# Hybrid decoder layer on eight cores: first-level scores and values taken from the input planes, and the state input in three parts

## The chip, the cores and the metric

One Trainium2 chip, one program on its 8 cores, no traffic between them. The metric is the device time of the slowest core in microseconds. Each core computes the output of 64 of the 512 positions (one residue class modulo 8) and reads all weights itself, so each core has its own full stream from memory.

## The reference, cut to what matters

```python
h = rms_norm(x, norm_mix_pre)                       # x: 512 positions x 2048
q, k, v, u, gate_a, gate_s = split(h @ w_in)        # q, k, v: 12 heads x 128
for g, (window, dilation) in enumerate(((128, 1), (512, 4), (2048, 16))):
    o, l = dilated_window_attention(q[g], k[g], v[g], slopes[g], window, dilation)
attn = sum(softmax(l over g) * o)                   # one softmax over the keys of all three levels
attn_branch = attn @ w_attn_up
y = gelu(s5_ssm(u, ...))                            # diagonal state space model over positions
ssm_branch = (y @ w_glu_v) * sigmoid(y @ w_glu_g)
merged = sigmoid(gate_a) * attn_branch + sigmoid(gate_s) * ssm_branch
x = x + rms_norm(merged @ w_out)
x = x + rms_norm((silu(n @ w_ffn_gate) * (n @ w_ffn_up)) @ w_ffn_down)    # n = rms_norm(x)
```

"First level" is g = 0: each query looks back over 128 positions at dilation 1, and so needs keys of all residue classes. Levels 1 and 2 need keys of two classes and of one.

## The kernel before

**The stream.** Weights arrive as pieces of 1 MB (128 x 2048 float32, 512 output columns by 512 rows of the contraction). 16 pieces `wh` are *heavy*: their product is taken for all 512 positions. 228 pieces `w` are *own*: their product is taken for the core's 64 positions (`own_piece`, L566), or for 128 positions in the chunks K1 and V1 (L562). Four more 1 MB loads bring x.

**Heavy pieces.** A heavy group h is one heavy piece in four quarters (`heavy_quarter`, L528). Before its product a quarter of the weights is split on ScalarE (`split_hi`, L750) and VectorE (`split_lo`, L931) into a high and a low fp32r part; x was split the same way into `a_both` (64 KB of each partition). A quarter is 12 matmuls of 512 moving columns: high x high, high x low, low x high for each of four banks. Groups 0 to 7 give u, the state space input (two chunks of 512 columns, 4 groups each); 8 to 11 give the keys of level 0 (`k0_t`), 12 to 15 its values (`v0`).

**Order.** `unit_order()` writes the order of TensorE by hand: in group h, two quarters, some own pieces, two quarters, more own pieces. `OWN_IN_GROUP` says how many own pieces lie in each of the 16 groups (at most 7, 70 in all: the 60 pieces of the front chunks and the first 10 of the GLU). The other engines walk the same list of steps `s`. After four own pieces a chunk is evicted by ScalarE (L780) and folded by four small matmuls (`fold_chunk`, L589). `hop(x)` turns one of 8 batches of state tables (L605) and multiplies it with u (L615), in steps given by `hop_at`; `scan_part` runs the scan over positions on VectorE (L1140 to L1145 in `add_scaled`, L1158 to L1161 in `scan_added`) in two halves of 16 pairs. `ssm_outputs` (L640) follows, and its result y is needed by the first GLU piece (`M_GLU`). Attention starts at step `AT["p", M_FREE]`, after the last heavy group: scores (L660), softmax on VectorE and ScalarE, 12 transposes (L671), the products with the values (L685), and `at_st` for the pieces of `w_attn_up` (`M_UP`).

**Slots.** Pieces land in 1 MB slots (8 KB of each partition). While `a_both` is in use there are four slots for own pieces and two for heavy ones; the eight slots inside `a_both` and five more come free only as the last heavy groups end (`freed_by_heavy`). SyncE issues every load in the order `LOADS`, and waits for the slot of each (L431: for an own piece's predecessor). u goes out to memory on ScalarE's queue (`store_u`) and comes back on SyncE's (`load_u`, L457), twice.

Of the kernel before, what the change touches and what calls it, by code (L numbers as in the profile page):

```python
# [28 lines left out]
P = 128  # L29
# [16 lines left out]
KEYS = SEQ + 2 * OWN + OWN  # L46
# [19 lines left out]
FRONT_CHUNKS = 15  # L66
M_GLU = 4 * FRONT_CHUNKS
M_UP = M_GLU + 16
M_OUT = M_UP + 4
M_FFN = M_OUT + 16  # L70
M_DOWN = M_FFN + 8 * FFC
PIECES = M_DOWN + 4 * FFC
C_K1, C_V1, C_Q, C_K2, C_V2 = 8, 9, 10, 13, 14
C_GLU, C_UP, C_OUT = 15, 23, 27
# [7 lines left out]
M_FREE = sum(OWN_IN_GROUP)  # L82

# [5 lines left out]
def unit_order():  # L89

    order, m = [], 0
    for h, n in enumerate(OWN_IN_GROUP):
        for half in range(2):
            order += [("q", h, 2 * half), ("q", h, 2 * half + 1)]
            more = n - n // 2 if half else n // 2
            order += own_units(m, more)
            m += more
    return order + own_units(M_FREE, PIECES - M_FREE)

# [4 lines left out]

SQUARES_AT = (AT["q", 0, 3], AT["q", 1, 1], AT["q", 1, 3], AT["q", 2, 1])
# [3 lines left out]
BATCH_EVERY = 5  # L109
FIRST_HOPS = (AT["q", 5, 0], AT["q", 8, 3])  # L110
U_LOAD_AFTER = [sum(OWN_IN_GROUP[:4 * c + 4]) + 4 for c in range(2)]
# [3 lines left out]
def hop_at(s):  # L115


    for half, first in enumerate(FIRST_HOPS):
        batch, part = divmod(s - first, BATCH_EVERY)
        if 0 <= batch < HALF and part < 3:  # L120
            return 3 * (HALF * half + batch) + part
    return None


def chunk_of(m):

    if m < M_GLU:
        return m // 4, m % 4, 4
    if m < M_UP:
        return C_GLU + (m - M_GLU) // 2, (m - M_GLU) % 2, 2  # L130
    if m < M_OUT:
        return C_UP + m - M_UP, 0, 1
    if m < M_FFN:
        return C_OUT + (m - M_OUT) // 4, (m - M_OUT) % 4, 4
    if m < M_DOWN:
        return C_FFN + (m - M_FFN) // 4, (m - M_FFN) % 4, 4
    return C_DOWN + (m - M_DOWN) // FFC, (m - M_DOWN) % FFC, FFC


C_WIDE = C_UP  # L140


def ended_at(s):

    if 0 <= s < len(UNITS) and UNITS[s][0] == "p":
        n, k, of = chunk_of(UNITS[s][1])
        return n if k == of - 1 else None
    return None


def last_piece(n):
    return [m for m in range(PIECES) if chunk_of(m)[0] == n][-1]

# [12 lines left out]
DIL_KB = 120  # L166
A_KB = tuple(range(0, 64, 8))
# [3 lines left out]
DIL_SLOT, K_SLOT = RAW_KB.index(DIL_KB), RAW_KB.index(KEY_KB)  # L171


def freed_by_heavy(slot):

    kb = RAW_KB[slot]
    if kb in A_KB:
        return HEAVY - 4 + kb // 16
    return HEAVY - 2 + HEAVY_RAW_KB.index(kb) if kb in HEAVY_RAW_KB else HEAVY - 1


def own_slots():

    free_at = []
    for slot in range(len(RAW_KB)):
        if slot < OWN_RAW:
            free_at.append(slot - 10)
        elif slot == DIL_SLOT:
            free_at.append(AT["p", M_GLU - 1])
        elif slot == K_SLOT:  # L190
            free_at.append(AT["p", M_FREE] + 5)
        else:
            free_at.append(AT["q", freed_by_heavy(slot), 3])
    prev = {}
    found = []
    for m in range(PIECES):
        slot = min(range(len(RAW_KB)), key=lambda s: free_at[s])
        found.append((slot, prev.get(slot, -1)))
        free_at[slot] = AT["p", m]
        prev[slot] = m  # L200
    return found
# [5 lines left out]
def load_order():  # L207

    order = [("h", 0), ("x", 0), ("x", 1), ("h", 1), ("x", 2), ("x", 3)]
    m = 0  # L210
    for h in range(2, HEAVY + 1):
        n = OWN_IN_GROUP[h - 1]
        ahead = min(n, 3)
        order += own_units(m, ahead) + ([("h", h)] if h < HEAVY else []) + own_units(m + ahead, n - ahead)
        m += n
    return order + own_units(M_FREE, PIECES - M_FREE)


LOADS = load_order()
# [11 lines left out]
def loads_into(load):  # L231

    return sum(1 for x in LOADS[:LOADS.index(load) + 1] if slot_of(x) == slot_of(load) and x not in TILEWISE)
# [19 lines left out]
SCAN_PARTS = (LAG - 1) + LAG // 2 + 4  # L253
SCAN_AT = tuple(first + BATCH_EVERY * (HALF - 1) + 3 for first in FIRST_HOPS)
assert SCAN_AT[1] + SCAN_PARTS <= OUTPUT_HOP


def scan_at(s):

    for half, first in enumerate(SCAN_AT):  # L260
        if first <= s < first + SCAN_PARTS:
            return half, s - first
    return None
# [5 lines left out]
def build(nc, A, out):  # L269
    ctx = ExitStack()  # L270
    with ctx:
# [19 lines left out]
        def arrived(load, k=0):  # L291
# [4 lines left out]
        k0_t = at_kb("k0_t", 128, [P, HEADS, SEQ])  # L296
        v0 = at_kb("v0", 136, [P, SEQ // P, HEADS * P])
# [6 lines left out]
        bl = [at_kb(f"bl{i}", kb, [P, BP, 2, LAG, CH]) for i, kb in enumerate((152, 191.5))]  # L304
# [4 lines left out]
        c_raw = at_kb("c_raw", 164, [P, 2, PAIRS, CH])  # L309
# [3 lines left out]
        p_t = [at_kb(f"p_t{i}", kb, [P, 6, P]) for i, kb in enumerate((172, 155))]  # L313
# [15 lines left out]
        slopes = at_kb("slopes", 205, [P, 2 * GROUPS])  # L329
# [6 lines left out]

        dist = at_kb("dist", 144, [P, KEYS])
        sc = [at_kb(f"sc{i}", kb, [P, KEYS]) for i, kb in enumerate((147, 152))]
# [33 lines left out]
        u_ev, u_kept, k0_ev, v0_ev = sem("u_ev"), sem("u_kept"), sem("k0_ev"), sem("v0_ev")  # L372
        u_stored = [sem(f"u_stored{t}") for t in range(4)]
        u_in = [sem(f"u_in{c}") for c in range(2)]
# [6 lines left out]
        scores, neg_max, exped, normed, probs_t, probs_c, heads, at_made = (  # L381
            sem(n) for n in ("scores", "neg_max", "exped", "normed", "probs_t", "probs_c", "heads", "at_made"))
# [25 lines left out]
        def _(sp):  # L408
# [14 lines left out]

            def slot_is_free(load):
                kind, i = load
                if kind == "h" and i > 1:
                    sp.wait_ge(heavy_done, 4 * (i - 1))
                if kind == "p":
                    slot, prev = RAW_SLOTS[i]
                    if prev >= 0:  # L430
                        sp.wait_ge(piece_done, prev + 1)  # L431
                    elif slot < OWN_RAW:
                        x_is_used(slot)
                    elif slot == K_SLOT:
                        sp.wait_ge(heads, 2)
                    elif slot == DIL_SLOT:
                        sp.wait_ge(piece_done, M_GLU)
                    else:
                        sp.wait_ge(heavy_done, 4 * freed_by_heavy(slot) + 4)

            def source(load):
                kind, i = load
                return A["x_t"][:, 2048 * i:2048 * i + 2048] if kind == "x" else A["wh" if kind == "h" else "w"][i]
# [4 lines left out]

            def load_u(c):

                for t in range(4):
                    sp.wait_ge(u_stored[t], 16 * (c + 1))
                if c:
                    sp.wait_ge(w_made, HALF)
                for lag in range(LAG):
                    col = OWN * CLASSES.index(LAG - 1 - lag)
                    sp.dma_start(u_all[CH * lag:CH * lag + CH, :, :],  # L457
                                 u_d[512 * c:512 * c + 512, col:col + OWN].rearrange("(g i) n -> i g n", i=CH)
                                 ).then_inc(u_in[c], 16)
# [6 lines left out]
            for load in LOADS[2:]:  # L466
# [7 lines left out]
                for c in range(2):  # L474
                    if load == ("p", U_LOAD_AFTER[c]):
                        load_u(c)
# [3 lines left out]
                if load == ("p", 12):  # L480
                    sp.dma_start(c_raw[:], A["ssm_c"]).then_inc(c_in, 16)
                if load == ("p", M_FREE - 3):
                    sp.wait_ge(y_made, 1)
                    sp.dma_start(dist[:], A["dist"]).then_inc(late_in, 16)
                if load == ("p", M_OUT + 6):
                    sp.wait_ge(heads, 2)
# [7 lines left out]
        def _(pe):  # L494
            def heavy_quarter(h, k):

                c, q = h // 4, h % 4
                if h:
                    pe.wait_ge(lo_ready, 4 * h + k + 1)
                    if c == 0:  # L500
                        pe.wait_ge(x_lo, 4 * q + k + 1)
                wh, wl = (w[:, :].rearrange("p (k n) -> p k n", n=512) for w in (heavy_high, heavy_low[h % 2]))
                xh, xl = a_both[:, 4 * q + k, 0, :], a_both[:, 4 * q + k, 1, :]
                first, last = q == 0 and k == 0, q == 3 and k == 3
                if h == 0:
                    pe.wait_ge(hi_ready, k + 1)
                    pe.wait_ge(x_hi, k + 1)
                    for t in range(4):
                        nc.tensor.matmul(ps[:, t, :], wh[:, k, P * t:P * t + P], xh, start=first, stop=False)  # L509
                    pe.wait_ge(x_lo, k + 1)  # L510
                    for t in range(4):
                        nc.tensor.matmul(ps[:, t, :], wh[:, k, P * t:P * t + P], xl, start=False, stop=False)
                    pe.wait_ge(lo_ready, k + 1)
                    for t in range(4):
                        mm = nc.tensor.matmul(ps[:, t, :], wl[:, k, P * t:P * t + P], xh, start=False, stop=False)
# [931 lines left out]
```

## Time and profile before

| | |
|---|---|
| median of 3 runs | 900.26 us (898.29 to 915.05) |
| the profiled execution | 897.15 us |
| span of its slowest core (core 4) | 895.6 us |
| spans of the eight cores | 882.2 to 895.6 us |
| TensorE busy | 760.2 us, 85% |
| VectorE, ScalarE, GpSimd busy | 22%, 15%, 10% |
| moved by DMA | 267.58 MB, mean 299 GB/s |

The profile is of one execution on core 4, the slowest core. The span runs from the first instruction to the last; the time of the run is 1.5 us more. The page gives three rows in 40 equal slices of 22.4 us each: the busy share of TensorE in tenths, the clock that it was granted in tenths of full speed, and GB/s.

### The profile page before, as it was taken

The numbers are of one execution on the slowest core, as the hardware profiler recorded it, in microseconds if no ns is written. First come the engines' busy times: TensorE is split into PE (matmuls) and PEld (weight loads), VectorE is DVE, ScalarE is ACT, GpSimd is POOL, SyncE is SP. The second block draws the span as 40 slices with busy tenths as digits, with TensorE's granted clock in tenths as the row PEclk, the third lists the DMA queues.
The fourth block names the chain that finished last, engine by engine and source line by source line (L and its number), as shares of the span: only waits on it lengthen the run. The fifth ranks groups of instructions, "written<-read, shape, count | busy, mean of one in ns | idle before, by whom it ended". The sixth has DMA issues, their size and how long they took to land.

```text
span 895.6 us, 10477 instructions; the slowest of 8 cores (882.2 to 895.6 us)
## 1 busy us (share of the span) xinstructions
PE 760.2 (85%) x3692; PEld 387.3 (43%) x3692; DVE 198.1 (22%) x458; ACT 136.5 (15%) x225; POOL 91.6 (10%) x104
## 2 busy tenths in 40 slices
PE   6999999998999968999999799777677776676674
PEld 5555656555565535665544333222222222222121
DVE  4444210188313883112011400000000000000001
ACT  6431111200112011213211111000000000000001
POOL 0058233500322000000000200000000000000000
PEclk9888888898999998999799799999999999999998
DMA  8967998587988995799999999999999999999993
GB/s 247 326 209 247 301 280 276 188 285 248 251 275 268 294 331 163 203 320 341 342 340 333 338 347 335 337 344 342 337 341 341 344 335 340 343 341 335 340 340 101
DMA packets 48818, 267.58 MB, mean 299 GB/s; under 512 B 13824, under 2 KB 14336, under 8 KB 17408
## 3 DMA queue, kind: packets, MB, share of 16 engines
q1 hardware_dynamic: 47616, 264.81, 90.8%
q10 hardware_dynamic: 1152, 2.10, 0.6%
q8 instruction: 32, 0.52, 0.2%
q14 instruction: 18, 0.15, 0.0%
HBM read 264.26 MB, written 2.62 MB: 298 GB/s over the span
## 4 chain that ended last, share of the span: by engine, by line
PE 52%; DMA 20%; SPq 19%; DVE 5%; issue 2%; ACT 1%; DVEq 0%; ACTq 0%
PE ps L566 20%; PE ps L528 18%; DMA raw<-w 18%; SPq L473 18%; PE ps L589 4%; PE ps L562 3%; DMA raw<-wh 2%; SPq L446 1%; PE ps L615 1%; PE ps L605 1%; DVE s_t L1145 1%; PE ps L695 1%; PE ps L685 1%; PE ps L509 1%; PE ps L625 1%
## 5 line engine op out<-in xcount | busy, mean ns | idle before, releaser
L566 PE MATMUL ps<-raw,h_st 128*64 128x512 f32 x704 | 169.5, 611 | 59.1 <-DMA raw<-w 53.1
L528 PE MATMUL ps<-a_both,heavy_high 128*128 128x512 f32 x352 | 122.1, 430 | 0.0
L566 PE MATMUL ps<-raw,f_st 128*64 128x512 f32 x352 | 85.8, 601 | 41.5 <-DMA raw<-w 41.2
L566 PEld LDWEIGHTS ps<-raw,h_st 128*64 128x64 f32 x704 | 50.6, 139 | 160.1 <-issue 159.3
L566 PE MATMUL ps<-raw,h_dil 128*64 128x512 f32 x416 | 106.4, 652 | 0.0
L528 PEld LDWEIGHTS ps<-a_both,heavy_high 128*128 128x128 f32 x352 | 70.8, 208 | 27.4 <-issue 14.6
L589 PEld LDWEIGHTS ps<-fold,ev 128*128 128x128 f32 x432 | 55.4, 199 | 44.6 <-issue 44.0
L931 DVE TENSOR_TENSOR heavy_low<-raw,heavy_high 128x512 fp32r<-128x512 f32 x64 | 46.5, 741 | 125.4 <-ACT heavy_high L750 123.5
L528 PE MATMUL ps<-a_both,heavy_low 128*128 128x512 f32 x176 | 73.6, 418 | 0.0
L566 PEld LDWEIGHTS ps<-raw,f_st 128*64 128x64 f32 x352 | 25.1, 136 | 96.8 <-issue 96.6
L589 PE MATMUL ps<-fold,ev 128*128 128x64 f32 x432 | 61.6, 288 | 6.0 <-ACT ev L780 6.0
L1016 DVE TENSOR_TENSOR f_st<-ps,act_t 128x256 f32<-128x256 f32 x11 | 4.7, 425 | 233.3 <-PE ps L589 233.3
L566 PEld LDWEIGHTS ps<-raw,h_dil 128*64 128x64 f32 x416 | 28.7, 146 | 54.7 <-issue 54.4
L528 PE MATMUL ps<-heavy_high,a_both 128*128 128x512 f32 x128 | 44.0, 411 | 8.3 <-DVE k_t L960 8.3
L750 ACT ACTIVATE heavy_high<-raw 128x512 fp32r<-128x512 f32 x64 | 38.4, 624 | 53.7 <-PE ps L528 28.5
L780 ACT ACTIVATE ev<-ps,rstd 128x512 f32<-128x512 f32 x22 | 15.1, 688 | 183.6 <-PE ps L566 182.2
L1336 POOL TENSOR_TENSOR og<-og,rs_n 128x320 f32<-128x320 f32 x1 | 1.2, 1237 | 387.5 <-DVE rs_n L1119 387.5
L528 PEld LDWEIGHTS ps<-a_both,heavy_low 128*128 128x128 f32 x176 | 36.5, 207 | 7.9
L780 ACT ACTIVATE ev<-ps 128x512 f32<-128x512 f32 x20 | 12.0, 600 | 182.5 <-PE ps L566 182.5
L1007 DVE TENSOR_TENSOR og<-ps,gains 128x256 f32<-128x256 f32 x8 | 3.4, 425 | 161.6 <-ACT sq L799 161.6
L528 PEld LDWEIGHTS ps<-heavy_high,a_both 128*128 128x128 f32 x128 | 24.9, 194 | 20.2 <-issue 14.8
L1308 POOL TENSOR_TENSOR bl<-ptmp 128x512 f32<-128x512 f32 x16 | 20.4, 1274 | 121.8 <-PE ps L605 120.2
(183 smaller groups left out, 602.1 us busy)
## 6 DMA issues: line engine op xcount, KB each, us to landing
raw<-w SPq DMA_DIRECT2D x227, 1024.0 KB, 28.6
raw<-wh SPq DMA_DIRECT2D x15, 1024.0 KB, 10.8
raw<-x_t SPq DMA_DIRECT2D x3, 1024.0 KB, 13.1
u_d<-u_st ACTq DMA_DIRECT2D x8, 256.0 KB, 10.6
u_all<-u_d SPq DMA_DIRECT2D x16, 128.0 KB, 7.4
raw<-wh SPq DMA_DIRECT2D x4, 256.0 KB, 7.3
raw<-x_t SPq DMA_DIRECT2D x4, 256.0 KB, 7.3
raw<-w SPq DMA_DIRECT2D x4, 256.0 KB, 26.3
```

Of the source, the lines that this page charges most:

```text
L446: sp.dma_start(raw[slot_of(load)][:, tile_cols(k)], source(load)[:, tile_cols(k)]).then_inc(tile_in[load][k], 16)
L473: sp.dma_start(raw[slot][:, :], source(load)).then_inc(raw_in[slot], 16)
L509: nc.tensor.matmul(ps[:, t, :], wh[:, k, P * t:P * t + P], xh, start=first, stop=False)
L528: mm = nc.tensor.matmul(ps[:, t, :], st, mv, start=first and i == 0, stop=last and i == 2)
L562: mm = nc.tensor.matmul(o, h_dil[:, 4 * j + k, :], w[:, k, :], start=first and k == 0, stop=last and k == 3)
L566: mm = nc.tensor.matmul(o[rows, :], own(4 * j + k), w[:, k, :], start=first and k < 2, stop=last and k >= 2)
L589: mm = nc.tensor.matmul(t_bank(n)[:, OWN * i:OWN * i + OWN], src[:, P * i:P * i + P], fold[:, :], start=True, stop=True)
L605: mm = nc.tensor.transpose(ps[:, 7, P * e:P * e + P], bl[b % 2][:, e, part, :, :].rearrange("p s c -> p (s c)"), ident[:, :])
L750: nc.scalar.activation(heavy_high[:, cols], raw[slot_of(("h", h))][:, cols], ACT.Copy).then_inc(hi_ready, 1)
L780: nc.scalar.activation(dst, ps[:, 4 + n % 2, :], ACT.Copy, scale=scale).then_inc(ev_done, 1)
L931: tt(heavy_low[h % 2][:, cols], raw[slot_of(("h", h))][:, cols], heavy_high[:, cols].bitcast(F32), ALU.subtract).then_inc(lo_ready, 1)
L1308: tt(bl[b % 2][:, :, ri, :, :], t0, t1, op).then_inc(bl_ready, 1)
```

## The change

- **Keys of level 0 are not computed.** Four heavy groups and their splits go. Instead the core's 64 queries of four heads are multiplied with the transposed key weights (`key_states`: 8 matmuls of 64 columns in float32 per call, 8 calls), split into `g_hi` and `g_lo` by ScalarE and VectorE, and multiplied with the planes of `a_both` (`key_scores`: 12 matmuls of 256 or 384 columns in fp32r per call, 8 calls; the moving operand is read in runs of 16 elements). The queries are cut into two halves of 32, and each half sees only the blocks of 128 keys that can lie in its window: 2 and 3 of the 4.
- **Values of level 0 are not computed.** Four more heavy groups go. The probabilities are multiplied with x by token, loaded anew as four 1 MB pieces (`token_sums`: 8 float32 matmuls of 128 or 256 columns per call, 640 columns for each 128 rows of x, 8 calls), copied out by ScalarE with the gain, and multiplied with the value weights (chunk `C_VO`: 4 own pieces, 16 matmuls of 128 columns each). The fold of that chunk adds levels 1 and 2.
- **The state input in three parts**: u as 512, 256 and 256 columns (heavy groups 0 to 3, 4 and 5, 6 and 7), loads of u in three, scans of 16, 8 and 8 pairs.
- **Order.** 8 heavy groups with 0, 2, 3, 7, 9, 10, 11 and 10 own pieces; then `key_states` and `key_scores` interleaved; then two chunks, token sums with `C_VO`, GLU. Softmax runs in two halves beside the two chunks. The gate chunks of attention come last of the front chunks.
- **Queues.** Heavy pieces and the loads of u and c move from SyncE's to ScalarE's queue. Slots inside `a_both` come free one by one with each `key_scores`.
- 16 heavy and 228 own pieces become 8 heavy, 232 own or key pieces and 4 of tokens by count of the lists; `dist` grows from 352 to 512 KB.

```diff
-HEAVY = 16
-OWN_IN_GROUP = (0, 2, 3, 6, 5, 5, 6, 6, 7, 7, 7, 6, 3, 3, 2, 2)
+U_HEAVY = ((0, 4), (4, 2), (6, 2))
+HEAVY = 8
+OWN_IN_GROUP = (0, 2, 3, 7, 9, 10, 11, 10)
...
+    order += [("g", 0, 0), ("g", 0, 1)]
+    for i in range(8):
+        order += [("s", i // 2, i % 2)] + ([("g", (i + 2) // 2, i % 2)] if i < 6 else [])
+    order += own_units(M_KEY + 4, M_TOKEN - M_KEY - 4)
+    order += [("x", 0, 0), ("x", 0, 1)]
+    for j in range(4):
+        order += ([("x", j + 1, 0)] if j < 3 else []) + own_units(M["own", C_VO, j], 1)
+        order += [("x", j + 1, 1)] if j < 3 else []
+    return order + own_units(M_GLU, PIECES - M_GLU)
...
+            def key_states(j, i):
...
+                    for head in range(HEADS):
+                        mm = nc.tensor.matmul(o[:, :, head, :], w[:, head, P * (2 * i + a):P * (2 * i + a) + P],
+                                              q_t[:, head, :], start=True, stop=True)
+            def key_scores(j, i):
+                pe.wait_ge(g_low, 2 * j + i + 1)
...
+                        for r, (st, mv) in enumerate(((hi, planes[0]), (hi, planes[1]), (lo, planes[0]))):
+                            mm = nc.tensor.matmul(ps[:, 2 + x, 0:KEY_COLS[x]], st, mv[:, blocks, :, :],
+                                                  start=kt == 0 and r == 0, stop=kt == KT - 1 and r == 2)
+            def token_sums(j, i):
...
+                    nc.tensor.matmul(ps[:, i, at:at + 256], x[:, 1, cols], p0_t[:, 1:3, :], start=a == 0,
+                                     stop=False)
...
+SCAN_PAIRS = ((0, 16), (16, 8), (24, 8))
+SCAN_EVERY = (2, 1, 1)
...
+            def load_heavy(h):
+                slot = slot_of(("h", h))
+                act.dma_start(raw[slot][:, :], A["wh"][h]).then_inc(raw_in[slot], 16)
```

## Rows read from the trace of the kernel before

**Rows 1.** Page, granted clock and GB/s by slice of 22.4 us
```profile
PEclk9888888898999998999799799999999999999998
...
GB/s 247 326 209 247 301 280 276 188 285 248 251 275 268 294 331 163 203 320 341 342 340 333 338 347 335 337 344 342 337 341 341 344 335 340 343 341 335 340 340 101
```
**Rows 2.** Windows, core 4: stretch, length, busy engines, then clock, DMA share, GB/s
```profile
66.40:180.00 113.60, 113.60 (x568) 67.82 (x567) 21.99 (x27) 21.52 (x38) 53.58 (x61) 0.81 0.86 258
...
0.00:313.00 313.00, 301.99 (x1436) 181.86 (x1438) 127.88 (x303) 72.41 (x116) 84.42 (x100) 0.89 0.87 264
313.00:410.00 97.00, 87.40 (x504) 55.29 (x502) 34.74 (x86) 17.48 (x28) 0.00 (x0) 0.96 0.81 260
410.00:881.00 471.00, 366.97 (x1736) 147.83 (x1732) 31.09 (x64) 44.10 (x78) 4.92 (x2) 0.97 0.99 338
881.00:895.60 14.60, 3.83 (x20) 2.32 (x20) 4.34 (x7) 2.52 (x4) 2.22 (x2) 0.71 0.10 36
...
409.30:497.50 88.20, 82.25 (x430) 41.98 (x428) 17.11 (x39) 19.36 (x36) 0.48 (x1) 0.92 1.00 338
```
**Rows 3.** Windows 60 to 185 us: cores 0, 3 and 4
```profile
60.00:185.00 125.00, 125.00 (x617) 74.57 (x616) 28.79 (x43) 22.93 (x41) 58.42 (x76) 0.82 0.84 252
...
60.00:185.00 125.00, 118.86 (x662) 72.34 (x660) 39.74 (x70) 24.31 (x43) 59.20 (x76) 0.99 0.96 285
...
60.00:185.00 125.00, 125.00 (x617) 74.52 (x616) 28.54 (x43) 22.67 (x40) 58.54 (x76) 0.82 0.83 255
```
**Rows 4.** Waits: who waited for whom, us, times, longest
```profile
PE ps L566 <- DMA raw<-w: 94.3, 90, 2.3
...
PE ps L528 <- DVE k_t L960: 8.3, 1, 8.3
...
SPq L431 <- PE ps L566: 311.9, 85, 21.6
```
**Rows 5.** Chain in order of time: start, us, what
```profile
86.81 6.46 PE ps L566 x24
93.27 6.52 PE ps L528 x24
...
129.12 1.07 PE ps L615 x32
...
147.71 1.22 PE ps L589 x8
...
234.52 3.44 PE ps L562 x8
...
292.31 5.69 PE ps L528 x24
298.00 5.33 PE ps L566 x24
...
491.47 1.09 PE ps L589 x8
```
**Rows 6.** Groups by line and shape: count | busy us, mean ns | idle before
```profile
L931 DVE TENSOR_TENSOR heavy_low<-raw,heavy_high 128x512 fp32r<-128x512 f32 x64 | 46.5, 741 | 125.4 <-ACT heavy_high L750 123.5 <-DVE s_t L1145 1.4 <-DVE s_t L1161 0.4
...
L605 PE MATMUL ps<-ident,bl 128*128 128x128 f32 x64 | 10.6, 291 | 0.0
...
L1140 DVE TENSOR_TENSOR scan_t<-lam,s_t 128x256 f32<-128x256 f32 x14 | 9.0, 642 | 1.0 <-DVE s_t L1037 0.3
...
L1158 DVE TENSOR_TENSOR scan_t<-lam,s_t 128x196 f32<-128x196 f32 x16 | 7.9, 494 | 1.4
...
L1140 DVE TENSOR_TENSOR scan_t<-lam,s_t 128x32 f32<-128x32 f32 x14 | 3.0, 212 | 0.9
...
L640 PE MATMUL ps<-s_t,c_blk 128*32 128x64 f32 x128 | 2.4, 222 | 1.3 <-issue 1.3
```
**Rows 7.** DMA issues, stores of u: engine, count, KB each, median us to landing
```profile
u_d<-u_st ACTq DMA_DIRECT2D x8, 256.0 KB, 10.6
```
**Rows 8.** Timeline of SyncE's queue, the first load of u
```profile
222.00 8.35 SPq L457 DMA_DIRECT2D u_all<-u_d  x8
```

More of the change, by code:

```diff
@@ L166 @@
 DIL_KB = 120
+DIST_KB, G_KB = HEAVY_RAW_KB
 A_KB = tuple(range(0, 64, 8))
@@ L204 @@
 RAW_SLOTS = own_slots()
[L207 to L219, printed above, removed]
+LOADS = [("h", 0), ("x", 0), ("x", 1), ("h", 1), ("x", 2), ("x", 3)] + own_units(0, PIECES)
 TILEWISE = (("h", 0), ("x", 0), ("p", PIECES - 1))
@@ L231, in loads_into @@
 def loads_into(load):
-    return sum(1 for x in LOADS[:LOADS.index(load) + 1] if slot_of(x) == slot_of(load) and x not in TILEWISE)
+    kind, i = load
+    if kind == "h":
+        return i // 2 + (i % 2)
+    heavies = sum(1 for h in range(1, HEAVY) if OWN_RAW + h % 2 == slot_of(load))
+    return heavies + sum(1 for x in LOADS[:LOADS.index(load) + 1]
+                         if x[0] != "h" and slot_of(x) == slot_of(load) and x not in TILEWISE)
 def split_step(h, k):
@@ L505, in heavy_quarter @@
[L505 to L515, printed above, removed]
+                if 0 < h < 4:
+                    pe.wait_ge(x_lo, 4 * h + k + 1)
@@ new lines, in heavy_quarter @@
+                for a in range(2):
+                    kt = 8 * (h % 2) + 2 * k + a
+                    xh, xl = a_both[:, kt, 0, :], a_both[:, kt, 1, :]
+                    for t in range(2):
+                        if kt == 0:
+                            pe.wait_ge(u_ev, bank + t + 1)
+                        cols = slice(512 * k + 256 * a + P * t, 512 * k + 256 * a + P * t + P)
+                        for i, (st, mv) in enumerate(((high, xh), (high, xl), (low, xh))):
+                            mm = nc.tensor.matmul(ps[:, bank + t, :], st[:, cols], mv, start=kt == 0 and i == 0,
+                                                  stop=kt == KT - 1 and i == 2)
@@ L563, in own_piece @@
                                               stop=last and k == 3)
+                    elif n == C_VO:
+                        for head in range(HEADS):
+                            cols = slice(P * head, P * head + P)
+                            mm = nc.tensor.matmul(o[rows, cols], px[:, j % 2, k, head, :], w[:, k, cols],
+                                                  start=first and k < 2 and head == 0,
+                                                  stop=last and k >= 2 and head == HEADS - 1)
                     else:
-                        rows = slice(OWN * (k % 2), OWN * (k % 2) + OWN)
                         mm = nc.tensor.matmul(o[rows, :], own(4 * j + k), w[:, k, :], start=first and k < 2,
```

682 lines of the change are left out of this document (399 added, 283 removed).

## The prediction

> **What bounds the kernel now.** I read the page's slices first. The clock and GB/s rows show two regimes: up to slice 17 the rate wanders between 163 and 331 GB/s, from slice 19 to the end it stands near 340 [rows 1]. Windows put numbers on it: 264 GB/s up to 313 us, 260 up to 410 us, 338 from 410 to 881 us with the DMA engines 0.99 busy, and 14.6 us of tail [rows 2]. The sum closes: 82.6 + 25.2 + 159.2 + 0.5 = 267.6 MB, the page's total. So the second half is the memory stream, and TensorE only waits for pieces there, 94.3 us in 90 short waits [rows 4]. The first half is TensorE: from 66.4 to 180 us it is busy for 113.6 of 113.6 us, at a granted clock of 0.81 of full speed [rows 2], while SyncE waits 311.9 us for own pieces to be consumed [rows 4]. Four slots cannot run ahead of it.
>
> Hence the rule by which I count: end = the moment from which the stream runs without a stop + bytes left / 0.338 MB per us + 14.6 us. Work taken from TensorE in the front gains only what it lets the stream move sooner; work taken after 410 us gains nothing; each MB added costs 3.1 us.
>
> **Bytes.** The heavy pieces fall from 16 to 8, the rest grows from 228 to 240 (4 key, 4 value, 4 token): 4 MB, or 4.2 million bytes, more, and 0.16 MB for the distances. The total becomes 272.0 MB, a cost of 13 us.
>
> **TensorE, step by step.** Units: a quarter takes 6.52 / 2 = 3.26 us at the clock of 0.81 and 5.69 / 2 = 2.85 us at full speed; an own piece 6.46 / 3 = 2.15 and 5.33 / 3 = 1.78 us; a K1 or V1 piece 3.44 for its 4 x 512 columns in float32; a fold 1.22 and 1.09; u times table 1.07 [rows 5]; four transposes 10.6 / 16 = 0.66 [rows 6], so a batch of hops is 2.4 us, 2.3 at full speed. Nothing changes up to the fourth heavy group, which began at 66.4 us.
> - Groups 3 to 5: 12 quarters 39.1, 26 own pieces 55.9, 6 folds 7.3, 4 batches 9.6: 111.9 us, to 178 us. I keep the low clock for as long as it lasted before, to 180 us [rows 2].
> - Groups 6 and 7: 8 quarters 22.8, 8 wide pieces 27.5, 13 own 23.1, 5 folds 5.5, 2 batches 4.6: 83.5 us. The last group has 11 MB of pieces besides distances and part of u in 33 us of TensorE, more than 0.338 MB per us brings, so 3 us of wait on data: to 265 us.
> - Eight `key_states`: a call is 8 float32 matmuls of 64 columns, twice a fold, 2.2 us: 17.4 us. Eight `key_scores`: 96 fp32r matmuls of 256 or 384 columns. No row has this shape. A matmul of the smallest moving size seen costs 1.09 / 8 = 0.136 us and one of 512 columns 5.69 / 24 = 0.237 [rows 5], so 13 to 23 us; by columns I take 0.13 and 0.18, 15 us. Two batches 4.6. Together 37 us.
> - Splitting there is hidden only if VectorE is free. It isn't: the second scan (8 pairs) is laid over steps 80 to 92. One half of 16 pairs costs 14 calls of six instructions and 16 of `scan_added`; a large instruction takes 0.64 us, the same for 32 elements 0.21, and a `scan_added` one 0.49 [rows 6]. A full half is about 41 us; 8 pairs lie between 20 and 41, and since the floor of 0.2 us stays I take 29 us. Of it 21 us and five low splits of 0.74 us [rows 6] stand against 19 us of TensorE in the same steps: TensorE waits some 7 us for `g_low`. Behind that wait stand the rest of the scores and the freeing of `a_both`. Stage end: 265 + 44 = 309 us.
> - To the first GLU piece: scores of levels 1 and 2 (2), 8 own pieces and 2 folds (16.4), softmax late by 2, nine transposes 1.5, token sums 10,240 float32 columns at 3.44 / 2048 us each = 17.2, `C_VO` between 1.78 and 3.44 a piece, since its four heads follow one another in one half of the array: 3 each, 12; outputs of the state space 2.4 + 1.3 [rows 5, 6]. 55 us: 364 us. Before, the heavy groups ended at 409.3 us with ten GLU pieces done inside them and attention still to come [rows 2]; ten GLU pieces and their five folds take 23 us, so the new order is there at 387 us, attention done.
>
> Gone without gain of its own: the value evictions, `attention_out`, the larger low splits on VectorE; all lay beside or inside what is counted. Gone for real: 32 quarters at about 2.85, 91 us of TensorE; come in: 17 + 15 + 17 + 12, 61 us, so 30 us less of work. The waits differ little: 7 + 3 + 2 us here, 8.3 us and some small ones there.
>
> **Queues.** Heavy pieces go to ScalarE's queue, so SyncE no longer waits for two kinds of slot in turn. The eight issues of a u load take 8.35 us of the issuing queue [rows 8], and ScalarE would be stopped for it, after a store that needs 10.6 us to land [rows 7]. Behind it stand evictions and high splits. For the first two loads 7 steps of 2 to 3 us lie between store and load, and the next eviction is two steps on: nothing. The third lies among the `key_states`, where the next high split is due within 8 us: 0 to 8 us, which I hold to be inside the 7 us counted.
>
> **The stream.** By 309 us all of x (4), heavy (8) and the first 67 of the list have landed: four key pieces and the eight slots of `a_both` come free one by one from about 272 us, so 12 pieces run after the 52nd and key ones. 79 x 1.0486 = 82.8 MB, u out and back 4.2, constants 1.1: 88.1 MB, against 81.6 MB before at 309 us. From there the stream has 15 slots, 46 us of lead. It needs the slots of the last token and value pieces at about 365 us, when TensorE leaves them: 2 us lost. End: 309 + (272.0 - 88.1) / 0.338 = 544 + 2 + 14.6 = 870 us of span; plus 1.5 us outside the span 871.5; this execution stood 3.1 us below the median of its runs, so 875 us for the median. As a check from the other end: the kernel before had 25.2 MB in the 97 us from 313 to 410, the stream would have moved 32.8; it gains there 22 us, and 6.5 MB of lead is 19 us, less 13 for the extra bytes: 28 us.
>
> **Rivals.**
> 1. *The low clock stays.* Over 60 to 185 us the clock was 0.82 on cores 0 and 4 and 0.99 on core 3, in the same code, with 617 and 662 matmul records [rows 3]. If it lasts through the scores, groups 6 and 7 cost 14% more (but are partly bound by data), +8, the rest up to the GLU +9: 892 us. For it: before, it ended in the ninth slice [rows 1] while TensorE was as busy as ever, so no row ties its end to a cause. Against: it did end, and the order up to there is much the same. 0.15.
>  The Trainium skill, "TensorE: Matmul & The Clock Gate", Part 1, says that a peak-current limiter takes the whole die to 13/16 of the clock once three of its cores run dense matmuls and holds it while the load lasts. By that rule 892 us would be right; the trace has the 0.81, but core 3 is on the die of core 0 (cores 0 to 3), and the load outlasts it.
> 2. *The chain to the GLU is late.* VectorE has third scan and softmax in turn; ScalarE copies the probabilities and token sums. From 370 us each us of delay is one of the end: 15 slots are full. At 20 us of delay past that point 892 us: 0.15. For it the 8.3 us wait on VectorE where a scan lay over evictions [rows 4].
> 3. *Slower.* The planes are read in runs of 16; if that or the form drops fp32r to the float32 rate, 30,720 columns at 3.44 / 2048 cost 51.6 us, not 15: +37, 912 us, slower than before. It decides from 25 us on, `key_scores` calls of 5 us. Against: the runs are contiguous within a plane's class, and a quarter reads the same bytes. 0.07.
>  The Trainium skill, "SBUF — State Buffer", on cachelines of 16 bytes, has no penalty for runs of four float32 or more. It stands against this rival, no row shows it.
> 4. *Front at full clock,* as core 3: 16 us less of 112, of which the stream can use most: 857 us. 0.11.
>
> The forecast itself 0.52, its own range 864 to 886.
>
> **How the numbers follow.** 2% is about what a measurement of this kernel tells from no change: 882 and 918 us. Faster: 0.43 of the forecast, 0.11 of rival 4, 0.03 of rival 2 (a short delay): 0.57. Same: 0.09 of the forecast, 0.15 of rival 1, 0.08 of rival 2, half of rival 3: 0.36. Slower: the upper half of rival 3 and a delay of over 45 us in rival 2: 0.07. The range takes in the forecast, rival 1 and most of 2 and 4, and leaves out rival 3 and the far ends: 852 to 903.
>
> **What would show it.** Right: first GLU piece (the product with `y_st`) near 364 us; GB/s near 340 from slice 14 or 15 on; `key_scores` calls of about 1.9 us; waits of the scores on `g_lo` of some 7 us; DMA total 272 MB. Wrong: a slice below 300 GB/s after 320 us (rival 2 if TensorE waits for VectorE or ScalarE there), `key_scores` calls over 4 us (3), a clock of 0.81 in slices 9 to 14 (1), or a last group starved of data for more than 3 us because four slots and two queues share one stream.

## The result, and the profile after

| | before | after |
|---|---|---|
| median of 12 runs | 898.03 us (896.88 to 915.05) | 904.63 us (901.27 to 917.46) |
| ratio after / before | | 1.0071, 95% interval 1.0047 to 1.0094 |
| span of the profiled execution, core 4 | 895.6 us | 902.6 us |
| spans of the eight cores | 882.2 to 895.6 us | 889.1 to 902.6 us |
| moved by DMA | 267.58 MB | 271.94 MB |

875 us was forecast, in a range of 852 to 903. The change costs 0.7% where the forecast had a gain of 2.8% (875 beside the 900.26 us of the kernel before). Some executions run in a slower state, with one die at a lower clock; all ratios are taken without them. The page of the profile after, beside [rows 1]:

```profile
PE 748.2 (83%) x3769; PEld 377.2 (42%) x3769; DVE 189.2 (21%) x522; ACT 126.8 (14%) x214; POOL 90.7 (10%) x104
...
PEclk9888867899999688999999788888889999999997
...
GB/s 247 313 200 254 298 210 222 264 261 308 157 270 321 271 241 320 339 340 345 320 343 346 339 335 325 341 347 341 337 340 341 334 344 331 341 342 343 338 337 105
DMA packets 49523, 271.94 MB, mean 301 GB/s; under 512 B 14016, under 2 KB 14528, under 8 KB 17600
...
SPq L512 30%; PE ps L614 20%; DMA raw<-w 9%; ACTq L923 7%; PE ps L567 5%; PE ps L690 4%; PE ps L554 3%; DMA raw<-wh 2%; PE ps L605 2%; DMA raw<-x_t 1%; PE ps L632 1%; PE ps L610 1%; PE ps L648 1%; PE ps L709 1%; PE ps L719 1%
```

The bytes are as counted and TensorE is busy for 12 us less (760.2 before). The rate stands near 340 only from slice 17 (361 us) on. In the chain that ended last stands a line nobody expected there: L923, the issue of `u_all<-u_d` on ScalarE's queue, with 7% of the span. Windows of the same core, beside [rows 2]:

```profile
66.40:180.00 113.60, 99.25 (x476) 56.40 (x475) 17.00 (x21) 15.10 (x27) 48.76 (x63) 0.77 0.82 251
...
309.00:350.00 41.00, 35.91 (x288) 29.23 (x288) 25.92 (x89) 7.70 (x13) 2.32 (x2) 0.84 0.75 242
...
0.00:309.00 309.00, 267.69 (x1248) 155.76 (x1248) 110.41 (x284) 61.55 (x96) 77.53 (x95) 0.85 0.83 260
...
350.00:885.00 535.00, 438.14 (x2201) 188.31 (x2201) 48.47 (x142) 55.04 (x101) 8.63 (x6) 0.92 1.00 338
100.00:140.00 40.00, 25.65 (x93) 14.36 (x91) 1.99 (x3) 3.01 (x6) 0.00 (x0) 0.68 0.73 208
```

From 66.4 to 180 us TensorE was busy all of the time before; now it idles 14.4 us, all of it between 100 and 140 us. At 309 us 80.3 MB have moved, not 88.1. From 350 us on nothing is lost: 338 GB/s with the DMA engines full. Now ScalarE's timeline in two of the three places where a u load is issued:

```profile
101.93 0.62 ACT L837 ACTIVATE heavy_high<-raw 128x512 fp32r<-128x512 f32 x1
102.02 27.53 ACTq L923 DMA_DIRECT2D u_all<-u_d  x8
129.71 0.69 ACT L867 ACTIVATE ev<-ps,rstd_c 128x512 f32<-128x512 f32 x1 [27.16 <-issue]
...
293.35 18.26 ACTq L923 DMA_DIRECT2D u_all<-u_d  x8
311.72 1.08 ACT L938 ACTIVATE g_hi<-ps 128x512 fp32r<-128x512 f32 x2 [17.89 <-issue]
```

Eight issues hold ScalarE for 27.5 us and for 18.3; the second load, at 203.0 us, holds it for 21.5. (The eight parts of the first load have 128 KB each, those of the other two 64 KB.) The 8.35 us of [rows 8] are the price that the forecast took over. That row is labelled the first load of u, but it is the second, at 222 us. The first in the kernel before, of the same size, took half as long again on the same queue:

```profile
103.13 12.34 SPq L457 DMA_DIRECT2D u_all<-u_d  x8
```

TensorE's timeline in the changed kernel shows who waits for the eviction and the split behind them:

```profile
130.76 1.94 PE L690 MATMUL ps<-fold,ev 128*128 128x64 f32 x8 [13.68 <-ACT ev L867]
225.66 1.09 PE L686 MATMUL ps<-ident,ev 128*128 128x128 f32 x4 [5.77 <-ACT ev L867]
313.25 0.77 PE L648 MATMUL ps<-a_both,g_hi 128*128 128x256 f32 x2 [12.97 <-DVE g_lo L1105]
```

That is 32.4 us of wait on core 4. The third is put down to VectorE, but `g_lo` is only made from `g_hi`, which came out of ScalarE at 311.7 us. A stopped TensorE frees no slot, the four slots fill, and the stream stops as well.

The other cores show that a held ScalarE is only part of it. For the first load all eight wait 10.0 to 13.7 us for an eviction. For the third, core 4 and two more wait 11.6 to 13.0 us for the scores' operands; the other five issue the eight parts in 4.3 to 7.9 us and then wait 9.0 to 10.5 us for u itself, which lands late. Core 0:

```profile
290.38 6.37 ACTq L923 DMA_DIRECT2D u_all<-u_d  x8
317.61 1.98 PE L719 MATMUL ps<-u_all,gt 128*64 128x64 f32 x32 [9.96 <-DMA u_all<-u_d]
```

Its eighth part landed 23.1 us after its issue, the other seven after 6.7 to 9.7. So small rows on ScalarE's queue beside the stream come late either way: the issue waits, or the data do.

The price of an issue is not even: the chain in order of time gives each of the first eight.

```profile
102.02 0.33 ACTq L923
102.38 1.17 ACTq L923
103.58 5.70 ACTq L923
109.31 13.04 ACTq L923
122.39 0.69 ACTq L923
123.10 3.23 ACTq L923
126.35 1.52 ACTq L923
127.91 1.65 ACTq L923
```

The first goes in 0.33 us, the third and fourth take 5.7 and 13.0. The waits cost more than their length: behind the two long ones, the granted clock is at half of full speed (1.2 GHz) for some 7 us. Windows of the 13.7 us wait and of what follows it, and of what follows the 13.0 us wait:

```profile
117.00:130.70 13.70, 0.08 (x1) 0.00 (x0) 0.00 (x0) 0.69 (x1) 0.00 (x0) 0.59 0.88 242
130.80:138.00 7.20, 7.20 (x22) 5.58 (x24) 0.69 (x1) 0.90 (x2) 0.00 (x0) 0.51 0.07 11
313.20:320.00 6.80, 6.75 (x29) 6.78 (x30) 5.17 (x32) 0.00 (x0) 0.00 (x0) 0.50 0.40 116
```

The second row also shows the stream at 11 GB/s: all slots were full. While ScalarE was held, the last pieces that SyncE had issued, up to 114 us, were under way:

```profile
96.75 17.38 SPq L512 DMA_DIRECT2D raw<-w  x5
```

Each of these issues takes 0.33 us, and from 114.1 to 140.3 us SyncE issues nothing. ScalarE's fourth issue nevertheless lasts until 122.4 us. So that issue was not waiting for one of SyncE's; what was still going on were the transfers of the pieces, the last of which landed at 129.8 us.

### The profile page after: what moved, and what is told of

Read it like the earlier page. It is cut to its first block, busy times and chain, and to the rows that moved or that the text cites. A ratio compares the mean times of both kernels' runs of the same rounds, so it can differ in the third digit from the quotient of the medians.

```text
span 902.6 us, 10671 instructions; the slowest of 8 cores (889.1 to 902.6 us)
## 1 busy us (share of the span) xinstructions
PE 748.2 (83%) x3769; PEld 377.2 (42%) x3769; DVE 189.2 (21%) x522; ACT 126.8 (14%) x214; POOL 90.7 (10%) x104
## 2 busy tenths in 40 slices
DMA packets 49523, 271.94 MB, mean 301 GB/s; under 512 B 14016, under 2 KB 14528, under 8 KB 17600
## 4 chain that ended last, share of the span: by engine, by line
PE 43%; SPq 31%; DMA 12%; ACTq 8%; DVE 3%; issue 2%; ACT 2%; DVEq 0%
SPq L512 30%; PE ps L614 20%; DMA raw<-w 9%; ACTq L923 7%; PE ps L567 5%; PE ps L690 4%; PE ps L554 3%; DMA raw<-wh 2%; PE ps L605 2%; DMA raw<-x_t 1%; PE ps L632 1%; PE ps L610 1%; PE ps L648 1%; PE ps L709 1%; PE ps L719 1%
## 5 line engine op out<-in xcount | busy, mean ns | idle before, releaser
L614 PE MATMUL ps<-raw,h_st 128*64 128x512 f32 x704 | 189.6, 675 | 43.8 <-DMA raw<-w 37.7
L614 PE MATMUL ps<-raw,h_dil 128*64 128x512 f32 x416 | 110.2, 670 | 3.0 <-DMA raw<-w 3.0
L690 PE MATMUL ps<-fold,ev 128*128 128x64 f32 x440 | 65.9, 296 | 21.9 <-ACT ev L867 21.9
L567 PE MATMUL ps<-a_both,heavy_high 128*128 128x512 f32 x128 | 46.6, 449 | 0.0
L1071 DVE TENSOR_TENSOR heavy_low<-raw,heavy_high 128x512 fp32r<-128x512 f32 x32 | 24.0, 772 | 87.3 <-ACT heavy_high L837 86.6
L867 ACT ACTIVATE ev<-ps 128x512 f32<-128x512 f32 x21 | 12.5, 597 | 186.6 <-PE ps L614 182.1
L554 PE MATMUL ps<-a_both,heavy_high 128*128 128x512 f32 x96 | 34.6, 446 | 1.5 <-DVE heavy_low L1071 1.5
L567 PEld LDWEIGHTS ps<-a_both,heavy_high 128*128 128x128 f32 x128 | 26.7, 217 | 10.1 <-issue 5.1
L614 PE MATMUL ps<-raw,y_st 128*64 128x512 f32 x128 | 29.8, 599 | 0.0
L614 PE MATMUL ps<-raw,m_st 128*64 128x512 f32 x128 | 29.2, 598 | 0.0
L605 PE MATMUL ps<-raw,h_dil 128*128 128x512 f32 x64 | 28.7, 597 | 0.0
L567 PE MATMUL ps<-a_both,heavy_low 128*128 128x512 f32 x64 | 27.6, 432 | 0.0
## 6 DMA issues: line engine op xcount, KB each, us to landing
raw<-wh SPq DMA_DIRECT2D x1, 1024.0 KB, 10.6
```

Of the source, the lines that this page charges most:

```text
L554: mm = nc.tensor.matmul(ps[:, t, :], st[:, cols[t]], mv, start=False, stop=last and i == 2)
L567: mm = nc.tensor.matmul(ps[:, bank + t, :], st[:, cols], mv, start=kt == 0 and i == 0, stop=kt == KT - 1 and i == 2)
L605: mm = nc.tensor.matmul(o, h_dil[:, 4 * j + k, :], w[:, k, :], start=first and k == 0, stop=last and k == 3)
L614: mm = nc.tensor.matmul(o[rows, :], own(4 * j + k), w[:, k, :], start=first and k < 2, stop=last and k >= 2)
L690: mm = nc.tensor.matmul(o, src[:, P * i:P * i + P], fold[:, :], start=True, stop=n != C_VO)
L867: nc.scalar.activation(dst, ps[:, 4 + n % 2, :], ACT.Copy, scale=scale).then_inc(ev_done, 1)
```

## The experiments

The experiments ran on three chips, and "the kernel before" has a median of its own on each: 897.1, 884.3 and 894.6 us. Across chips only ratios are compared.

### First chip: who issues the loads of u

**The u loads on SyncE.** The changed kernel, with `load_u` taken from ScalarE's steps and put into SyncE's list, behind piece m:

```diff
+                for c, m in enumerate((15, 35, M_KEY + 4)):
+                    if load == ("p", m):
+                        load_u(c)
...
-                    if s == U_LOAD_AT[c]:
-                        load_u(c)
```

> The changed kernel with one thing moved: the three loads of u are issued by SyncE (behind its 16th, 36th and 57th listed piece), not by ScalarE. Theory A (ScalarE is held: its three sets of eight issues took 27.5, 21.5 and 18.3 us, against 8.35 us on SyncE before, and TensorE stood idle behind evictions and high splits): TensorE's idle time in 100 to 140 us falls from 14 us to under 3, the wait of the scores on g_lo of 13 us to under 6, the first product with y_st comes at 355 to 370 us instead of 397, and the time is 870 to 885 us. Theory B (the new order and the extra work are slow by themselves: scans beside the splits, four slots, small groups): the wait only moves to the stream, the time stays within 1% of 904.

Measured: 876.06 us (874.45 to 877.49), ratio to before 0.9773 (0.9749 to 0.9796); span 872.9 us on core 2, cores 863.5 to 872.9. The first product with `y_st` comes at 366.7 us (400.6 in the changed kernel; the 397 of the expectation is the end of a wait just ahead of it). Its windows:

```profile
66.40:180.00 113.60, 109.05 (x546) 60.79 (x544) 22.98 (x33) 18.39 (x32) 55.98 (x68) 0.79 0.90 271
...
309.00:350.00 41.00, 36.92 (x244) 25.04 (x241) 26.22 (x107) 11.83 (x26) 6.07 (x5) 0.92 1.00 342
...
0.00:309.00 309.00, 289.00 (x1504) 176.32 (x1506) 129.27 (x354) 67.36 (x106) 77.66 (x95) 0.90 0.88 276
350.00:857.00 507.00, 388.25 (x1997) 159.94 (x1997) 27.73 (x55) 45.26 (x78) 4.92 (x2) 0.98 1.00 339
...
100.00:140.00 40.00, 35.45 (x163) 17.60 (x163) 3.37 (x5) 5.42 (x10) 7.20 (x6) 0.76 1.04 281
```

Up to 350 us it moves 85.3 + 14.0 = 99.3 MB where the changed kernel moves 80.3 + 9.9 = 90.2. 9.1 MB at 0.338 MB per us are 27 us; the spans differ by 29.7. The waits of 13.7, 5.8 and 13.0 us are gone; what is left in their places is one wait for data, beside the first load (with it TensorE idles 4.6 us from 100 to 140 us, where under 3 were expected):

```profile
102.84 14.23 SPq L511 DMA_DIRECT2D u_all<-u_d  x8
...
115.39 3.68 PE L632 MATMUL ps<-raw,h_dil 128*64 128x512 f32 x8 [4.55 <-DMA raw<-w]
```

One edit of placement thus gives the forecast time. Against the changed kernel's own ratio, measured apart from this, it is 0.9773 / 1.0071 = 0.970.

**The kernel before, with its u loads on ScalarE.** The same placement without the rest of the change (`load_u(c)` nine steps after the last quarter of each chunk of u, on ScalarE).

> The kernel before with one thing moved: its two loads of u are issued by ScalarE, seven steps behind the stores, as in the changed kernel. Theory A: each set of eight issues takes over 20 us, evictions behind it are late, TensorE idles 10 us or more at each of the two, and the time grows by 10 to 25 us, to 908 to 923. Theory B: within 0.5% of the kernel before.

Measured: 921.74 us (910.04 to 932.77), ratio 1.0241 (1.0162 to 1.0321). The time is the one that theory A gave, its steps are not: the issues take 13.2 and 9.7 us, not over 20, and on the slowest core no eviction is waited for behind them (on core 5 one is, for 5.9 us). TensorE waits 6.98 us for u itself there, behind the first load, and on seven of the eight cores 5.7 to 10.5 us. (A wait of 3.85 us for an eviction, at 219 us on the slowest core, lies ahead of the second load, and five cores of the kernel before have it too, with 3.0 to 4.0 us.) The old order suffers from the placement too, through the late landing. The granted clock up to 313 us is 0.84 here against 0.89 before [rows 2], so not all of the 2.4% is the placement's, and no share is given.

**The u loads on GpSimd.**

> The changed kernel with the three loads of u issued by GpSimd between its state tables. Theory A: what matters is that ScalarE is free, whichever queue carries the loads: 870 to 890 us, unless the small rows land so late that the hops wait for them, which would show as waits of the products with u_all. Theory B: within 1% of 904.

Measured: 877.79 us (876.26 to 886.26), ratio 0.9826 (0.9767 to 0.9885). GpSimd is held for 5.2, 4.5 and 4.5 us by eight issues, and nothing is queued behind it that is urgent. What the two good places have in common is that no eviction stands behind the issue, and that no product waits 3 us or more for u. The first load begins at nearly the same time in the three kernels, 102.0, 102.8 and 104.0 us. The wait for a piece beside the first load is here too, and longer, though SyncE issues nothing but pieces; so it does not come from SyncE being held by u:

```profile
118.14 3.68 PE L614 MATMUL ps<-raw,h_dil 128*64 128x512 f32 x8 [7.21 <-DMA raw<-w]
```

**The stream held during the load.** u stays on ScalarE, and SyncE stops until it has landed:

```diff
+                for c, m in enumerate((12, 33, M_KEY + 3)):
+                    if load == ("p", m):
+                        sp.wait_ge(u_in[c], 16 * LAG)
```

> The changed kernel, u loads on ScalarE as they are, but SyncE waits for each of them to land before it issues further pieces (behind its 13th, 34th and 56th listed piece). It tells why the issues are slow. If they are slow because 1 MB pieces share the DMA engines with rows of 256 bytes, the eight issues take 8 to 15 us each time instead of 27.5, 21.5 and 18.3. If an issue on ScalarE is slow by itself, they take as long as before. The total time is not the point: the stream is stopped three times, 895 to 915 us.

Measured: two runs only, 900.62 and 917.05 us, so no ratio is given; span 899.1 us. No gain, but it bears on the cause of the long issue:

```profile
101.48 8.39 ACTq L926 DMA_DIRECT2D u_all<-u_d  x8
205.46 4.17 ACTq L926 DMA_DIRECT2D u_all<-u_d  x8
303.19 3.93 ACTq L926 DMA_DIRECT2D u_all<-u_d  x8
...
125.44 8.84 PE L617 MATMUL ps<-raw,h_dil 128*64 128x512 f32 x24 [19.47 <-DMA raw<-w]
221.33 9.94 PE L608 MATMUL ps<-raw,h_dil 128*128 128x512 f32 x16 [8.78 <-DMA raw<-w]
```

With the stream held the same eight issues take 8.4, 4.2 and 3.9 us, a third to a fifth. The hold moved to TensorE as waits for data, 28 us of them. So it is not ScalarE that issues slowly: an issue is slow while the 1 MB pieces keep the DMA engines busy. That it waits for its requests to be taken in is an inference. The Trainium skill, "Perfetto Trace Analysis", "DMA Instruction — HWDGE (DVE, Sync)", says that the profiled window of an issue lasts until its descriptors are generated, and that the DMA engines may start on them earlier when they are more than the descriptor buffer holds. The trace agrees as far as it goes: a first issue in 0.33 us, a fourth in 13.04. The buffer itself is in no row.

### Second chip: one load at a time, and what else evens out the stream

**Third load alone on ScalarE, first load alone on ScalarE.** The other two stay on SyncE.

> The version with u loads on SyncE, but the third load back on ScalarE. In the changed kernel its eight issues held ScalarE for 18.3 us and the scores waited 13 us for g_lo. Theory A (each load costs what TensorE waits behind it, and the stream with it): the wait of the scores is 10 to 13 us again, the time 876 + 8 to 13 = 884 to 889 us. Rival (one late load is taken up by slack; the cost needs all three): within 3 us of 876.

> The same with only the first load back on ScalarE. In the changed kernel its issues took 27.5 us and a fold waited 13.7 us for its eviction. Theory A: the same wait, the stream at about 210 GB/s in 100 to 140 us instead of 281, the time 884 to 890 us. If the costs of the three loads add up, the first and third together are 16 to 24 of the 28.6 us. Rival: within 3 us of 876.

Measured: 874.5 us, ratio 0.9891 (0.9875 to 0.9906), and 876.39 us, ratio 0.9907 (0.9887 to 0.9927). The third load holds ScalarE for 17.76 us and the first for 23.67, and in each kernel the wait of the whole change comes back at its place, and only there (core 0 of each, the slowest):

```profile
284.91 0.76 PE L666 MATMUL ps<-a_both,g_hi 128*128 128x256 f32 x2 [12.47 <-DVE g_lo L1123]
```

```profile
129.13 1.94 PE L708 MATMUL ps<-fold,ev 128*128 128x64 f32 x8 [10.91 <-ACT ev L885]
```

The first fence is of the kernel with the third load, the second of the one with the first. Against 0.9773 they cost 1.2 and 1.3% if that ratio holds on this chip, where the version with all on SyncE did not run. The expectations were in us of the first chip, 884 to 889 and 884 to 890; as ratios these are 0.985 to 0.991 and 0.985 to 0.992, and both measured ratios lie inside. The third load does it in both ways again: on cores 1 and 2 its issues take 6.9 and 7.0 us, and TensorE waits 10.3 and 8.7 us for u.

**Heavy pieces back on SyncE's queue**, in turn with the own pieces as in the kernel before, u on SyncE too.

> The version with u loads on SyncE, and the heavy pieces on SyncE too, in the order of the kernel before: the ScalarE queue then carries only the stores of u and c. It tells whether the other half of the move of queues matters. Theory A: six heavy pieces of 1 MB need one short issue each, nothing waits behind them on ScalarE; but on SyncE an own piece whose slot is not free can hold a heavy one back: 874 to 882 us. Rival (any second queue beside the stream costs): under 872 us.

Measured: 865.12 us (862.7 to 866.5), ratio 0.9776 (0.9753 to 0.9799), beside the 0.9773 with them on ScalarE's queue.

**u in parts of three, three and two**, each part behind a piece of the stream.

> The version with u loads on SyncE, but each load is issued as 3, 3 and 2 of its eight parts behind three pieces of the stream in turn, so that SyncE isn't held for 14.2, 6.1 and 6.9 us at a stretch. In the version with eight at a stretch TensorE waited 4.6 us for a piece behind the first load. If that hold costs the stream: 868 to 874 us. If the small rows cost the same wherever they stand: 874 to 878 us. A hop that waits for u_all would show as a wait on u_all.

Measured: 869.47 us, ratio 0.9813 (0.9787 to 0.984). TensorE still waits 3.8 and 5.7 us for data near the first load. That is no better than eight at a stretch, and a little above both ranges of the expectation (878 us would be 0.979). Neither ratio is below the 0.9773 of the first chip: moving the heavy pieces to ScalarE costs nothing that shows across the chips.

### Third chip: both placements on one chip

**The u loads on SyncE, again; the changed kernel as it is, again.** No edit to either.

> The same kernel as the one with all three u loads on SyncE, run again so that it shares a chip with the others of this call. Theory (each load issued by ScalarE costs its share of the 3%): the ratio to the kernel before is again near 0.977. Rival (the 0.977 belonged to the chip of the first call): above 0.985, and the shares of the single loads come out smaller.

> The changed kernel as it is, on the same chip as the others of this call. Theory: ratio 1.004 to 1.010 to the kernel before, 3% above the version with the loads on SyncE. Rival: the two ratios lie within 2% of each other here, so that part of the first call's distance was the chip's.

Measured: 880.01 us (873.93 to 886.96), ratio 0.9859 (0.9727 to 0.9992), and 899.37 us (889.72 to 903.81), ratio 1.0042 (0.9989 to 1.0096). The two ratios lie 1.8% apart here, with wide intervals, and lay 3.0% apart before. So the rival of each expectation came true and the full 3.0% did not repeat, though 1.0042 itself lies in the range given for the changed kernel. The changed kernel's issues are shorter on this chip's slowest core, 22.9, 14.4 and 8.7 us, and its waits are 9.7 us for the eviction and 9.8 for the third part of u. And the version with SyncE had a lower clock in part of the front, as its windows show:

```profile
66.40:180.00 113.60, 104.62 (x560) 58.33 (x562) 25.80 (x39) 18.58 (x33) 57.73 (x72) 0.87 0.91 281
180.00:309.00 129.00, 127.19 (x588) 78.85 (x585) 65.00 (x225) 14.44 (x25) 11.95 (x10) 0.82 0.81 257
```

The clock is 0.82 from 180 to 309 us, where it was 1.00 on the first chip. That is rival 1, in a run of its own: the first GLU piece starts at 380.6 us instead of 366.7, and the span is 885.4 us instead of 872.9, 12.5 us more, across two chips. Within this one execution the cores point the same way: at 0.95 to 1.00 in that stretch six of them begin the GLU at 350.6 to 372.9 us, at 0.86 and 0.82 the other two at 373.6 and 380.6 (their clocks up to 180 us differ as well).

**Second load alone on ScalarE.**

> Only the second load of u is issued by ScalarE, the other two by SyncE. Theory (each load that ScalarE issues holds the evictions behind it, and the prices add up): the whole change is 3.0% above the version with all on SyncE, the first load alone was 1.3%, the third 1.1%, so the second should be 0.5 to 0.8%, with TensorE waiting some 5 us on an eviction by ScalarE near 215 us. Rival (the costs are hidden by slack unless they follow one another): within 0.2% of all on SyncE.

Measured: 883.47 us (877.02 to 886.51), ratio 0.9857 (0.9765 to 0.9948). Beside 0.9859 no cost shows, but with these intervals the expected 0.5 to 0.8% could not be told from none. On core 7, the slowest (span 883.2), the issue takes 12.9 us and no wait of over 2 us follows it. That core ran at 0.82 over this stretch. On cores 0, 1 and 5, at 0.93 to 0.97, the issue takes 18.6 to 21.6 us and TensorE waits 5.5, 3.0 and 5.5 us for the eviction, near the 5.8 of the changed kernel's own profile; on the other three faster cores no wait of 3 us follows. So the wait exists, and here the cores that set the time are slow for another reason.

**Parts of three and heavy pieces on SyncE together.**

> Loads of u on SyncE in parts of three, three and two, each part behind a piece of the stream, and the heavy pieces on SyncE in turn with the own pieces as in the kernel before. Each edit alone gave 0.978 and 0.981. Theory A (both only even out the same small waits for data in groups 3 to 7): 0.975 to 0.979, no better than the heavy pieces alone. Theory B (they take away different waits): 0.965 to 0.973. If the four slots are the limit, waits for the slot take the place of those for data and it is 0.98 or more.

Measured: 873.87 us (873.26 to 876.93), ratio 0.9774 (0.9736 to 0.9812), as theory A has it. The three lowest ratios of the study are 0.9773, 0.9774 and 0.9776, and all three kernels have the u loads on SyncE; the other two measurements with them there gave 0.9813 and 0.9859.

## Why the prediction was wrong, step by step

**The step that failed is "Queues".** It put the issue of a u load at 8.35 us, from SyncE's row [rows 8], and took it over to ScalarE's queue as if an issue had a price of its own. The row was the second load's; SyncE's first had taken 12.34 us, so the price was uneven already in the trace of the kernel before. The first two loads were costed at "nothing", the third at "0 to 8 us" inside the 7 counted. The profile shows 27.5, 21.5 and 18.3 us of held queue on core 4, and 13.7 + 5.8 + 13.0 us of TensorE. A second term was not in the sum at all: how late u lands on this queue, for which five of the eight cores wait 9.0 to 10.5 us at the third load. The "7 steps of 2 to 3 us" between store and load cover the store's landing, not the issue. The issue has only the two steps up to the next eviction, 4 to 6 us, so that even 8.35 us were 2 to 4 too many for "nothing". The count of the store's 10.6 us [rows 7] was harmless: the stores now land in 2.9 us.

**What hung on it.** 88.1 MB at 309 us were 80.3, and the end of the scores, forecast for 309 us, came at 339.6. The first GLU piece began at 400.6, not 364:

```profile
L614 PE MATMUL ps<-raw,y_st x56: 592/592/644, 400.6 to 419.0; 128*64 128x512 f32 x56
```

**The rest of the sum comes out right, as the version on SyncE shows, partly by luck.** Its last score ends at 306.7 us (309), its first GLU piece is

```profile
L632 PE MATMUL ps<-raw,y_st x128: 592/592/644, 366.7 to 406.4; 128*64 128x512 f32 x128
```

at 366.7 us (364), its span is 872.9 us (870) and its median 876.06 (875). From the first GLU piece to the end it is 506 us in the forecast and in this run, 502 in the changed kernel, and 496 to 506 in the eight kernels of the second and third chip, so this piece's start is the mark to read. Errors cancel inside it, though. The groups 6 and 7 began at 184.8 us, not 178, and the first `key_states` came at 270.4, not 265: waits for data, 4.6 us of them at 115 us, were not in the sum. And the "7 us" of wait for `g_low` did not occur: 0.17 and 0.70 us. So the stretch from the first `key_states` to the last score took 36.3 us, not 44, and the next, up to the first GLU piece, 60.0, not 55: TensorE waits 4.1 us for an eviction there and 3.8 for the copies of the token sums. The timeline of VectorE in that version shows how the 7 us went away: an instruction of the scan over 8 pairs is short, and the low splits find room between them.

```profile
275.87 0.69 DVE L1106 TENSOR_TENSOR g_lo<-ps,g_hi 128x512 fp32r<-128x512 f32 x1 [0.34 <-ACT g_hi L941]
276.48 0.40 DVE L1298 TENSOR_TENSOR scan_t<-lam,s_t 128x128 f32<-128x128 f32 x1
276.79 0.27 DVE L1299 TENSOR_TENSOR scan_t<-lam,s_t 128x64 f32<-128x64 f32 x1
```

**By single terms:** a `key_states` call took 1.90 us (2.2), `key_scores` 1.79 (1.9), a `C_VO` piece 2.6 (3), `token_sums` 2.2 (17.2 / 8 = 2.15). All are read off the timelines.

**The rivals.** 1, the low clock stays, was not what made the change slower, but it exists: 12.5 us on the third chip against the first, where 17 were forecast. In the changed kernel's profile the first slices of low clock after 180 us begin with the 13.0 us wait (slices 14 to 16); slices 23 to 30, at 0.7 and 0.8, lie in the part that the stream bounds. 2, the chain to the GLU is late, was right in its form (a few us of delay before the GLU piece are as many at the end) and wrong in its place: ScalarE late, at 102, 203 and 293 us, not after 309. 3, strided planes at the float32 rate, is out with 1.79 us a call: 0.149 us for a matmul of 320 columns on average, as much for each column as the 0.237 us for 512 of [rows 5]. The Trainium skill, "SBUF — State Buffer", on cachelines, says that consecutive accesses to the same 16-byte line get full bandwidth; the prediction drew from it that runs of four float32 or more cost nothing, and the 1.79 us agree with that. 4, the front at full clock, is seen on the second chip: from 66.4 to 180 us the clock is 0.97 in the version with the heavy pieces on SyncE, whose first GLU piece starts at 355.3 us and whose median is 865.12 us; the kernel before took 884.3 us there. The forecast for it was 857, for the changed kernel itself.

**What remains open.** That the placement of the loads is the cause is shown by moving them, to two other engines. The shares of the three loads (about 1.3% for the first, 1.2% for the third, the second not resolved) come from different chips, and the size of the whole was 3.0% once and 1.8% once. How much of it is the held ScalarE and how much the late u was not separated. That the long issue is a full buffer is inferred from the 0.33 and 13.04 us and from the held stream, and was not tried by itself.

## What to carry to other kernels

Price a DMA issue by what runs beside it, not by one row of another queue, and ask two things of the new place: what is queued behind the issuing instruction on its engine, and when the data will land. A transfer of many small rows beside a saturated stream belongs on a queue with nothing urgent behind it; here SyncE and GpSimd both served, and 24 small DMAs on the evicting engine took the whole gain of the forecast. Where the kernel ends in a stretch at full stream rate, one mark ahead of it (here the first GLU piece) tells the end within about 10 us.

## What the hardware showed that was not expected

- **Eight issues of one load cost 3.9 to 27.5 us.** For the three loads in turn, on the slowest core of each kernel: ScalarE beside the stream 27.5, 21.5, 18.3; with the stream held 8.4, 4.2, 3.9; SyncE, itself the stream's issuer, 14.2, 6.1, 6.9; GpSimd 5.2, 4.5, 4.5. Over all cores ScalarE takes 24.0 to 27.5, 15.3 to 21.5 and 4.3 to 18.3 us, SyncE 12.5 to 17.0, 5.2 to 7.6 and 3.7 to 8.4: for the third load the ranges overlap. The Trainium skill, "DMA: Bandwidth & Descriptors", "Issuing engines are not separate DMA queues", says that DMAs of all issuers end on the same 16 engines and interleave, and that issuing from several engines only saves the time of initiating them, which is usually small beside the DMA itself. The first half agrees with the held stream. The second does not fit this load: its fourth issue alone took 13.04 us, where a part took 13.2 us (median) from issue to landing, and the measurement decides.
- **GpSimd's rows land no sooner.** The 128 KB parts of its first load took 16.4 us (median) from issue to landing, ScalarE's 13.2, those on SyncE 10.2; for the 64 KB parts it was 8.6, 16.8 and 8.1. In the first load GpSimd is free sooner, the data are not; in the other two its parts land about as soon as SyncE's.
- **Half clock behind a wait.** After 13.7 us of idle TensorE ran at 0.51 of full speed for 7.2 us while fully busy, and at 0.50 for 6.8 us after 13.0 us. At the 0.8 of the stretch before, the work of the 7.2 us would have taken 4.6, so the first wait cost 2.6 us on top (an estimate).
- **One program, three chips.** The kernel before had medians of 897.1, 884.3 and 894.6 us, and the version with u on SyncE ran 180 to 309 us at a clock of 1.00 in one profile and 0.82 in another.
